# The scan's causal mask moved into TensorE's accumulation, and the decays taken from PSUM by ScalarE, head by head

## The diff under test

TensorE adds, for each head, a second matmul into the same accumulation of `pr`: the mask (1e30 above the diagonal, 0 elsewhere) times a negative identity, a new constant of 128 columns. VectorE's subtract-and-clip is gone. ScalarE takes the Exp straight from `pr` in PSUM, in eight instructions of 128 columns, with the negated cumulative sum as bias; `CS` is stored negated for it. The next chunk's `pr` now waits for ScalarE's Exp of the chunk before, and no longer for VectorE.

```diff
+    c[:, C_NEGID:C_NEGID + P] = -np.eye(P)
...
-            step(V.tensor_copy(H[:, CS, :, :], pcs[:, 0, :, :]))
+            step(V.tensor_scalar(H[:, CS, :, :], pcs[:, 0, :, :], -1.0, None, ALU.mult))
...
-            V.tensor_tensor(H[:, TOEND, :, :], H[:, ETOT, :, :], H[:, CS, :, :], ALU.subtract).then_inc(small_in, 1)
+            V.tensor_tensor(H[:, TOEND, :, :], H[:, ETOT, :, :], H[:, CS, :, :], ALU.add).then_inc(small_in, 1)
...
-                    pe.wait_ge(seg_ok, base + c + PRIMED)
+                    pe.wait_ge(e_ok, base + c + PRIMED)
                     for h in range(HG):
-                        last = nc.tensor.matmul(pr[:, h, :], H[:, DTA, c, h:h + 1].to_broadcast([P, P]), K.upper, start=True, stop=True)
+                        nc.tensor.matmul(pr[:, h, :], H[:, DTA, c, h:h + 1].to_broadcast([P, P]), K.upper, start=True, stop=False)
+
+                        last = nc.tensor.matmul(pr[:, h, :], K.maskB[:, S - P:S], K.consts[:, C_NEGID:C_NEGID + P], start=False, stop=True)
                     last.then_inc(r_done, 1)
...
-                    act.wait_ge(seg_ok, base + (c + 1) + PRIMED)
-                    nc.scalar.activation(dec[a][:, :, :], dec[a][:, :, :], ACT.Exp).then_inc(e_ok, 1)
+                    act.wait_ge(r_done, base + (c + 1) + PRIMED)
+                    act.wait_ge(w_lo, before(base, c, 2) + PRIMED)
+                    act.wait_ge(w_ok, before(base, c, 2) + PRIMED)
+                    if c == 0:
+                        act.wait_ge(heads_ok, i + 1 + PRIMED)
+                    for h in range(HG):
+                        last = nc.scalar.activation(dec[a][:, h, :], pr[:, h, :], ACT.Exp, bias=H[:, CS, c, h:h + 1])
+                    last.then_inc(e_ok, 1)
...
-                    dve.wait_ge(r_done, base + (c + 1) + PRIMED)
-                    for h in range(HG):
-                        last = V.tensor_scalar(dec[a][:, h, :], pr[:, h, :], H[:, CS, c, h:h + 1], 0.0, ALU.subtract, ALU.min)
-                    last.then_inc(seg_ok, 1)
```

More of the change, by code:

```diff
@@ L88 @@
 C_BLK = C_GDESC + NG
-NC_ = C_BLK + (NBLK - NE)
+C_NEGID = C_BLK + (NBLK - NE)
+NC_ = C_NEGID + P
 def constants():
@@ L1344, in scan_stage @@
         bt_ok, xs_ok, e_ok, ss_ok = (st.sem(n) for n in ("bt_ready", "xs_ready", "decay_ready", "squares"))
-        cbm_ok, seg_ok, xdt_ok, yi_ok, y_ok, st_ok = (st.sem(n) for n in ("cbm_ready", "seg_ready", "xdt_ready", "yi_ready", "y_ready", "state_ready"))
+        cbm_ok, xdt_ok, yi_ok, y_ok, st_ok = (st.sem(n) for n in ("cbm_ready", "xdt_ready", "yi_ready", "y_ready", "state_ready"))
         w_lo, w_ok, xde_ok, faded, skip_ok, skipped, gated = (st.sem(n) for n in ("w_low_ready", "w_ready", "xde_ready", "faded", "skip_ready", "skipped", "gated"))
```

## The program it belongs to

```python
cs = jnp.cumsum(dtq * a_g, axis=1)
seg = cs[:, :, None] - cs[:, None, :]
decay = jnp.exp(jnp.where(causal[None, :, :, None, None], seg, -jnp.inf))
xdt = x * dtq[..., None]
cb = jnp.einsum('bign,bjgn->bijg', cq, bq)
y = jnp.einsum('bijgh,bjghp->bighp', cb[..., None] * decay, xdt)
y = y + jnp.einsum('bign,bghpn->bighp', cq, state) * jnp.exp(cs)[..., None]
to_end = jnp.exp(cs[:, -1:] - cs)
state = state * jnp.exp(cs[:, -1])[..., None, None] + jnp.einsum('bjgn,bjghp->bghpn', bq, to_end[..., None] * xdt)
```

## Baseline

| what | value |
|---|---|
| time, median of 3 runs | 3094.9 us (3092.76 to 3096.42) |
| profiled execution, its own time | 3095.24 us |
| its span in the trace | 3093.3 us |
| granted TensorE clock, mean | 0.937 |
| TensorE matmul, busy | 2749.4 us (89%) |
| VectorE, busy | 1939.6 us (63%) |
| ScalarE, busy | 1550.5 us (50%) |
| GpSimd, busy | 885.5 us (29%) |
| first and last `dec` of VectorE (line 1467) | 1892.8 and 2160.0 us |

### Profiler output for the unedited kernel

How to read it: one execution, slowest core, us unless ns; L and a number is a source line. 1 busy time by engine, 2 the same in 40 slices (tenths; PEclk the granted TensorE clock), 3 DMA queues, 4 the chain that set the end, 5 groups by cost and what they waited for, 6 DMA issues and landing times. The chain is left out here.

```text
span 3093.3 us, 42605 instructions
## 1 busy us (share of the span) xinstructions
PE 2749.4 (89%) x14154; PEld 2220.6 (72%) x14154; DVE 1939.6 (63%) x2384; ACT 1550.5 (50%) x1752; POOL 885.5 (29%) x664
## 2 busy tenths in 40 slices
PE   7998999978999999669979995777798799999992
PEld 6885676857888778558867884665687588888782
DVE  5335766348888888642015555777453588888885
ACT  5134554217888888521113332333221388888883
POOL 0000000003444333241124444888000134344440
PEclk9998999989999999859989998888899899999996
DMA  4224120148999999623113324333211599999995
GB/s 150 80 56 142 40 58 2 54 145 316 376 374 374 375 374 374 253 75 96 61 55 95 95 88 138 107 106 90 109 48 34 202 387 384 374 377 370 369 365 206
DMA packets 314863, 601.47 MB, mean 194 GB/s; under 512 B 33144, under 2 KB 102288, under 8 KB 314640
## 3 DMA queue, kind: packets, MB, share of 16 engines
q1 hardware_dynamic: 281808, 533.06, 49.3%
q0 software_dynamic: 19136, 33.61, 2.9%
q10 hardware_dynamic: 13824, 33.56, 2.8%
HBM read 549.78 MB, written 86.00 MB: 206 GB/s over the span
## 5 line engine op out<-in xcount | busy, mean ns | idle before, releaser
L2251 DVE TENSOR_TENSOR moe_w_low<-moes_raw,moe_w_high 128x2048 fp32r<-128x2048 f32 x384 | 867.5, 2286 | 158.6 <-ACT moe_w_high L2180 157.9
L2180 ACT ACTIVATE moe_w_high<-moes_raw 128x2048 fp32r<-128x2048 f32 x384 | 724.3, 1915 | 115.9 <-PEq L150 55.9
L2047 POOL COPY moe_pick<-moes_tokens 128x1 int32 (+1 forms) x64 | 88.5, 1383 | 595.0 <-PE moe_px L2096 594.2
L1764 POOL MEMSET moes_xg<- 128x1024 f32 x4 | 3.7, 964 | 852.1 <-POOLq L157 852.1
L174 PE MATMUL moe_pg<-moe_w_high,moe_x_high 128*128 128x512 f32 x512 | 205.7, 402 | 4.0 <-DVE moe_x_low L2301 4.0
L174 PE MATMUL moe_py<-moe_w_high,moe_h_high 128*128 128x512 f32 x512 | 209.0, 408 | 0.0
L174 PE MATMUL moe_pu<-moe_w_high,moe_x_high 128*128 128x512 f32 x512 | 204.3, 399 | 0.0
L176 PE MATMUL moe_pg<-moe_w_high,moe_x_low 128*128 128x512 f32 x512 | 201.8, 394 | 0.0
L176 PE MATMUL moe_py<-moe_w_high,moe_h_low 128*128 128x512 f32 x512 | 201.0, 393 | 0.0
L176 PE MATMUL moe_pu<-moe_w_high,moe_x_low 128*128 128x512 f32 x512 | 200.7, 392 | 0.0
L175 PE MATMUL moe_pg<-moe_w_low,moe_x_high 128*128 128x512 f32 x512 | 200.4, 391 | 0.0
(11 more groups left out here) (384 smaller groups left out, 6568.5 us busy)
## 6 DMA issues: line engine op xcount, KB each, us to landing
moes_raw<-in_w_gate SPq DMA_DIRECT2D x128, 1024.0 KB, 12.1
moes_raw<-in_w_up SPq DMA_DIRECT2D x128, 1024.0 KB, 12.6
moes_raw<-in_w_down SPq DMA_DIRECT2D x128, 1024.0 KB, 12.1
comb_rows<-Y SPq DMA_DIRECT2D x32, 512.0 KB, 8.8
conv_raw<-in_w_in_ssd SPq DMA_DIRECT2D x24, 512.0 KB, 4.8
XC<-conv_c ACTq DMA_DIRECT2D x24, 512.0 KB, 2.9
HN<-plan_hn SPq DMA_DIRECT2D x16, 512.0 KB, 3.0
gate_raw<-in_w_in_ssd SPq DMA_DIRECT2D x16, 512.0 KB, 4.0
```

Source lines behind the costliest of these rows:

```text
L1764: nc.gpsimd.memset(M.xg[a][:, :], 0.0).then_inc(cleared, 1)
L2047: nc.gpsimd.tensor_copy(pick[a][:, :], M.tokens[:, bass.ds(b, 1)]).then_inc(picked[a], 1)
L2180: nc.scalar.activation(wh[c % SPLIT_SLOTS][:, :], M.raw[j][:, :], ACT.Copy).then_inc(w_high, 1)
L2251: nc.vector.tensor_tensor(wl[j][:, :], M.raw[c % RAW_SLOTS][:, :], bits(wh[j][:, :]), ALU.subtract).then_inc(w_low, 1)
```

## Measured

The kernel now needs 1.1% more time.

The changed kernel takes 3127.95 us (median of 4 runs, 3127.04 to 3129.04), against 3094.85 us before: a ratio of 1.0108, 95% interval 1.009 to 1.0125. That is 33.1 us slower.

The account below looks back on a forecast made before the run. TensorE, at 8.2 us a chunk against GpSimd's 7.79, was to become the scan's limit. Start, steps and end summed to 7.4 us a group, some 30 us for four, giving 3123 us, range 3107 to 3138.

Parts of the forecast that it names:

- VectorE's 2.14 us a chunk: Scan, each chunk: the change takes 2.14 us of work from VectorE, which was said not to set the pace.
- the limit of a steady chunk: Steady chunks of the scan: TensorE, needing 8.2 us a chunk, was to replace GpSimd with its 7.79 us as limit.
- TensorE's own work before the change: Steady chunks: about 6.4 us a chunk, with TensorE idling 1.19 us ahead of the state product and little elsewhere.
- the five later steps: Five steady steps of each group, after the first two: each was to grow by 0.4 us, 2 us in all.
- at most 2.2 us: ScalarE's eight Exps of a chunk: at most 8 x 0.28 = 2.2 us.
- the loop through the Exp and back: Exp, next sums, turned x, its copy, next Exp: 7 to 7.6 us, just inside TensorE's 8.2.
- The start of a group: Up to the first Exp: doubled first sums take 6 to 7.5 us, VectorE's 2.14 go; about +3 us.
- The first step: From a group's first Exp to its second, about 4.3 us, running ahead of GpSimd: was to grow by about 2.6 us.
- The second step: From a group's second Exp to its third, about 6.9 us, running ahead of GpSimd: was to grow by about 1.3 us.
- the end of a group: End of each group in the scan: with less queued on GpSimd, it was to give back about 1.5 us.
- The way to a faster kernel: Scan: added passes fall wholly into TensorE's waits, GpSimd takes 7.4 us a chunk; about 3084 us, chance of faster 0.06.

## Looking back

### Why the prediction was right in sum, and where it missed

The kernel became 33.1 us slower, where about 28 to 30 were forecast, and the range held it (3107 to 3138 us). The main cause is the beginning of each of the scan's four groups, where nothing hides TensorE's sums. Two parts of the change lengthen it about equally. The mask's matmuls double those sums: added alone to the old kernel they made the scan 17.4 us longer. And the next chunk's sums may start only when ScalarE's eight Exps have read the last ones: with ScalarE's read in VectorE's place but without the mask, the scan was 15.0 us longer, 12.4 of it in the first step of the groups, from their first Exp to the second. The whole change made it 32.1 us longer, and 25.7 of these fall before the second Exp of the groups. Of the rest most is that eight Exps take 2.18 us where the one of before took 1.06.

- That VectorE's 2.14 us a chunk would buy nothing in the steady steps was right: its busy time in a group fell from 50.8 to 34.1 us, and without the mask too the step stayed at the 7.78 us of before. Only in the first step, without the mask, did the missing clip bring the next Exp 0.93 us sooner.
- That the limit of a steady chunk would pass from GpSimd to TensorE was right: TensorE then runs without a wait. The size was off. The step was to be 8.2 us and was 7.84, against 7.78 before. The term that failed is TensorE's own work before the change, put at 6.4 us; with 1.79 us for the mask's passes at the full clock (half of the 3.58 from the sums to the turned x), 7.84 means 6.05. TensorE had 1.7 us of waits to fill and not 1.4: ahead of the state product the gap was 1.35 us and not the 1.19 of the recorded wait (1.89 from the turned x before the change, 0.54 after it), and some 0.4 more lay in small gaps elsewhere. So the five later steps grew by 0.5 us a group, not by 2.
- For the eight Exps "at most 2.2 us" was right, as they take 2.18, but not for its reason: it counted 0.28 us each, the time of a copy, and one Exp takes 0.40; only because they overlap do eight stay below 2.2. That the loop through the Exp and back stays inside TensorE's steady step was right: the next sums start 0.7 us after the last Exp. The Trainium skill, "ScalarE: Activation LUTs", section "What ACT_TABLE_LOAD costs", gives an instruction with a bias from memory about 280 ns + 0.833 ns a column and an overlap of some 93 ns between neighbours, an estimate of 2.4 us for the eight. One took 0.40 us here, eight 2.18, so the overlap is (8 x 0.40 - 2.18) / 7 = 0.15 us; the measurement decides.
- The start of a group was to cost 3 us more up to the first Exp. Its own terms do not give that: first sums of 6 to 7.5 us instead of 3.78, less VectorE's 2.14, are 0.1 to 1.6 more. It cost 1.7 in the mean (1.2 to 2.5) up to the Exp's start, and 2.8 up to its end. The first sums do grow by 2.9 us in the third group, and part of them then runs at the full clock. VectorE's clip, which the forecast named as saved there, was not on that path: before the change it ran beside ScalarE's table load and copies and was done 0.78 us ahead of the Exp.
- The first step was to grow by 2.6 us, and grew by 4.7. This is the largest miss. The forecast had the second sums at the full clock, and its 2.6 is also a little less than its own loop of 7 to 7.6 us gives against the 4.3 of before. In the trace the sums wait 2.0 us for the Exps, run at 0.39 us for two matmuls, and go over to 0.64; the mean granted clock of that step is 0.81. With the mask alone, where no such wait stands, they ran at 1.00 in 3.58 us. With the wait cut to 0.97 us the step fell from 9.0 to 6.35 us in two groups and to 7.97 in the two in which the clock fell again. Adding the 1.03 us of shorter wait to the 6.35 gives 7.4 us for the whole wait at the full clock, an estimate, inside the forecast's loop; the other 1.6 us of the 9.0 are the lower clock.
- The second step was to grow by 1.3 and grew by 0.8; the end of a group, with less queued on GpSimd, was to give back 1.5 and gave nothing. It lost 0.3 from the last Exp's start, as the Exps last longer, and from GpSimd's last W multiply to the next group it takes 11.7 us in both kernels. The later steps leave GpSimd as full as before (7.78 us of work in one step of 7.84, 7.7 in one of 7.78), so no backlog was saved.
- The way to a faster kernel was that TensorE's added passes fall wholly into its waits and that GpSimd, with VectorE quieter, needs only 7.4 us a chunk. It did not come: TensorE's waits took all but 0.06 us of the passes in a steady step, but GpSimd's six instructions still took 7.5 to 7.8 us there.

In sum the forecast had 7.4 us a group and the scan lost 8.0; the steady steps and the end, forecast at 0.5 together, came out at 0.8, and too much at the start stood against too little in the first step. That the sum came so near is in part luck.

### What to carry to other kernels

Before work is moved to an engine "with idle time", look at where a pipelined loop starts: a fill step has no neighbour chunk to hide behind, and four short fills cost more here (25.7 us) than all the steady steps (1.1 us for sixteen). A buffer that one engine refills and another empties is handed over at the end of the reader's whole batch; splitting the release in two halves gave back 7.1 us of the scan's 32.1 (4.9 us of the whole time). When a bottleneck is relieved while another engine is nearly as full, count all of that engine's waits, small gaps too: TensorE could use all of its 1.7 us.

### What the runs showed that was not expected

TensorE's clock did not depend on its last wait alone. With the release by halves, after the same 0.97 us wait and with the same instructions, it stayed at its full level in two groups and fell to the lower one in two others (1.00 and 0.79 in the mean of step 1). After a start at the full clock, bought with transposes, it was lower and not higher in the step that followed, in three groups of four (0.66 against 0.81 in the third). Before each of these falls TensorE had stood in two waits close together, 1.8 us for ScalarE's copy of B and then the one for the Exps, but so it had in the two groups without a fall; with the first wait alone, before the change and with the mask alone, the clock of that step was 1.00. What decides this was not settled here.
